# Five more raw chunk slots for a streamed transformer block, and a different place for the split of the turned rows

**Profile.** One profiled execution on the slowest core, in us unless ns is written; L12 is line 12 of the kernel. 1 busy time (PEld: TensorE's weight loads), 2 busy tenths in 40 slices (PEclk: granted clock), 3 DMA queues, 4 the chain that ended last, 5 costly groups with the idle time before them and its releaser, 6 DMA issues.

```text
span 348.0 us, 4328 instructions; the slowest of 8 cores (339.7 to 348.0 us)
## 1 busy us (share of the span) xinstructions
PE 325.2 (93%) x1731; PEld 272.2 (78%) x1731; DVE 245.7 (71%) x273; ACT 204.5 (59%) x250; POOL 11.4 (3%) x24
## 2 busy tenths in 40 slices
PE   0799999999999999999999999999999999999682
PEld 0588998875579989999889888888888888887572
DVE  0775585788595597876597746549989797869643
ACT  1871457317846665756448729366877767666612
POOL 3000101000000000000000000000200000000000
PEclk9999999899999999999999999999999999999988
DMA  4999992006709899997699993469999999999401
GB/s 74 367 338 325 335 298 99 1 0 163 201 0 259 261 286 334 249 324 219 200 302 309 287 294 99 146 180 283 320 337 339 331 339 330 337 336 342 154 0 60
DMA packets 13684, 82.26 MB, mean 236 GB/s; under 512 B 2144, under 2 KB 2144, under 8 KB 4576
## 3 DMA queue, kind: packets, MB, share of 16 engines
q1 hardware_dynamic: 13664, 81.99, 74.8%
HBM read 81.46 MB, written 0.52 MB: 236 GB/s over the span
## 4 chain that ended last, share of the span: by engine, by line
PE 65%; issue 28%; DMA 2%; DVE 2%; ACT 1%; POOL 1%; SPq 0%; POOLq 0%; DVEq 0%; ACTq 0%
PE PS L1063 16%; PE PS L1065 16%; PE PS L1064 16%; PE PS L1071 9%; DMA raw<-xt 2%; PE PS L1241 2%; PE PS L1083 1%; PE PS L1358 1%; PE PS L1084 1%; POOL cols L409 1%; PE PS L1304 1%; PE PS L1267 1%; PE PS L1148 1%; PE PS L1097 0%; ACT sf L498 0%
## 5 line engine op out<-in xcount | busy, mean ns | idle before, releaser
L690 DVE TENSOR_TENSOR rlo<-raw,rhi 128x2048 fp32r<-128x2048 f32 x61 | 138.6, 2287 | 27.3 <-ACT rhi L423 27.1
L423 ACT ACTIVATE rhi<-raw 128x2048 fp32r<-128x2048 f32 x61 | 116.3, 1915 | 28.1 <-PE PS L1065 10.6
L1063 PE MATMUL PS<-rhi,THL 128*128 128x512 f32 (+1 forms) x144 | 55.8, 388 | 0.0
L1065 PE MATMUL PS<-rhi,THL 128*128 128x512 f32 (+1 forms) x144 | 55.0, 382 | 0.0
L1064 PE MATMUL PS<-rlo,THL 128*128 128x512 f32 (+1 forms) x144 | 55.0, 382 | 0.0
L1065 PEld LDWEIGHTS PS<-rhi,THL 128*128 128x128 f32 x144 | 27.0, 188 | 5.8
L1064 PEld LDWEIGHTS PS<-rlo,THL 128*128 128x128 f32 x144 | 27.1, 188 | 5.4
L1063 PEld LDWEIGHTS PS<-rhi,THL 128*128 128x128 f32 x144 | 27.1, 188 | 5.4
L1063 PE MATMUL PS<-rhi,WKH 128*128 128x512 f32 x64 | 27.0, 421 | 0.0
L1065 PE MATMUL PS<-rhi,WKL 128*128 128x512 f32 x64 | 26.3, 411 | 0.0
L1064 PE MATMUL PS<-rlo,WKH 128*128 128x512 f32 x64 | 26.2, 410 | 0.0
(11 more groups left out here) (204 smaller groups left out, 581.1 us busy)
## 6 DMA issues: line engine op xcount, KB each, us to landing
raw<-gate SPq DMA_DIRECT2D x11, 1024.0 KB, 9.5
raw<-up SPq DMA_DIRECT2D x11, 1024.0 KB, 10.2
raw<-down SPq DMA_DIRECT2D x11, 1024.0 KB, 13.4
raw<-xn SPq DMA_DIRECT2D x4, 1024.0 KB, 15.4
raw<-wog SPq DMA_DIRECT2D x4, 1024.0 KB, 9.2
raw<-wv SPq DMA_DIRECT2D x4, 1024.0 KB, 11.5
raw<-mk SPq DMA_DIRECT2D x4, 1024.0 KB, 12.9
raw<-wout SPq DMA_DIRECT2D x4, 1024.0 KB, 7.5
```

The lines of the kernel that those rows point to most:

```text
L423: sc.activation(rhi[HSLOT[m]][:, :], raw[SLOT[m]][:, :], ACT.Copy).then_inc(hi_ready, 1)
L690: v.tensor_tensor(rlo[SLOT[m]][:, :], raw[SLOT[m]][:, :], rhi[HSLOT[m]][:, :].bitcast(F32), ALU.subtract).then_inc(lo_ready, 1)
L1063: mm(dst, wh, xh, start=first and k == 0, stop=False)
L1065: ins = mm(dst, wl, xh, start=False, stop=last and k == len(tiles) - 1)
```

**Old kernel.**

| what | value |
|---|---|
| time, median of 3 (lowest, highest) | 348.23 us (347.94, 350.97) |
| profiled execution: its own time, span of its slowest core | 350.75 us, 348.0 us |
| spans of the 8 cores | 339.7 to 348.0 us |
| mean granted TensorE clock of the cores | 0.986 to 0.998 |
| busy: TensorE, VectorE, ScalarE | 93%, 71%, 59% |
| read from HBM, mean rate | 81.46 MB, 236 GB/s |

**Task.**

```python
def reference(x, mem, ...):                 # S = 1024 rows, D = 1024, fp32
    memn = rmsnorm(mem, norm_mem)           # 256 memory rows
    h = x + mlstm_mix(rmsnorm(x, norm_mix), ...)       # 4 heads, causal
    h = h + cross_attn(rmsnorm(h, norm_x), memn, x_w_q, x_w_kv, x_w_o)
    h = h + swiglu(rmsnorm(h, norm_ffn), f_w_gate, f_w_up, f_w_down)
    return rmsnorm(h, norm_final)

def swiglu(xn, w_gate, w_up, w_down):       # D_FF = 2816
    return (jax.nn.silu(xn @ w_gate) * (xn @ w_up)) @ w_down
```

**Patch.** Five slots of 8 KB per partition are added to the ring. They lie in memory that earlier stages use: one behind the turned rows' own region, and two each in regions last read by the memory-value products and by cross attention. The table of slots treats each as held until a given chunk has been used (`wv` 3, `mv` 3, `xo` 0). ScalarE splits the turned rows ahead of the chunk at distance four, and no longer behind it; VectorE likewise.

```diff
-def slot_table(plan, uses, slots):
-
-    held, slot, last = [-1] * slots, [], []
+def slot_table(plan, uses, slots, late=()):
+
+    held, slot, last = [-1] * slots + [uses.index(chunk) for chunk in late], [], []
     for chunk in plan:
         s = min(range(slots), key=lambda i: held[i])
...
-    SLOT, LAST = slot_table(PLAN, USES, NR)
+    LATE = (("wv", 3), ("mv", 3), ("mv", 3), ("xo", 0), ("xo", 0))
+    SLOT, LAST = slot_table(PLAN, USES, NR, LATE)
...
-        for i in range(NR):
-            at = take(4 * CHUNK)
+        ring_at = [take(4 * CHUNK) for _ in range(NR)]
+        area = take(32768 + 32832 + 32768 + 16640)
+        a1, a2 = area + 16384, area + 32768
+        a3 = a2 + 32832
+        a4 = a3 + 32768
+        ring_at += [area + 8 * FT * P, a2 + 16448, a2 + 16448 + 8192, a3, a3 + 8192]
+        assert 8 * FT * P + 4 * CHUNK <= 32768
+        for i, at in enumerate(ring_at):
             raw.append(sb_at(f"raw{i}", [P, CHUNK], at))
             rlo.append(sb_at(f"rlo{i}", [P, CHUNK], at, F32R))
...
-        raw_loaded = [sem(f"raw_loaded{i}") for i in range(NR)]
+        raw_loaded = [sem(f"raw_loaded{i}") for i in range(NR + len(LATE))]
...
             for b in range(NB):
                 w = ff_width(b)
-                hi_to(ff_chunks("gate", b)[-1] + AHEAD)
+                hi_to(ff_chunks("gate", b)[-1] + AHEAD - (1 if b else 0))
                 if b:
                     a_split(b - 1)
+                    hi_to(ff_chunks("gate", b)[-1] + AHEAD)
...
                 if b:
-                    lo_to(ff_chunks("gate", b)[-1] + AHEAD)
+                    lo_to(ff_chunks("gate", b)[-1] + AHEAD - 1)
                     a_lo_part(b - 1)
```

More of the change, by code:

```diff
@@ L131, in build_block @@
         PRE = W + HALO
[L132 to L135, removed]
         KF = sb_at("KF", [P, H, W], area)
```

**After the run.** Change in run time: -0.58%.

The changed kernel took 348.38 us against 350.11 us of the kernel before, as medians of 20 runs each; the ratio is 0.9942 with a 95% interval of 0.9918 to 0.9966. By the ratio that is 0.6% faster, where 1.3% and a time of 341.5 to 346.8 us were forecast.

A forecast was written before the change was run, and what follows sets the result against it. TensorE bounds feed-forward, but at the end waits for turned rows behind late loads. Wait 4.7 plus clock 1.7 us gave 6.4 off 350.75 (about 344.4); 4 to 5 off the 348.23 median: 343.7 us, range 341.5 to 346.8.

The forecast's parts named there:

- What bounds the end: End of the feed-forward stage: TensorE stands 4.24 us for turned rows behind late down chunks; 4.7 us on the slowest core.
- the fall of the clock: After TensorE's wait at the end: granted clock 0.83 for 10 us, about 1.7 us more.
- The two down chunks that it took for the last: End, ScalarE: waits 2.13 and 1.37 us for them to land; only behind them come the turned rows' two halves.
- the loads would run up to five chunks ahead: Feed-forward loads: five more slots let them run up to five chunks ahead, some 13 to 16 us.
- the new order costs nothing: End: splitting turned rows one chunk earlier takes a 1.9 us copy from ahead of them; no work is added.
- The sum: Profiled execution: 4.7 + 1.7 = 6.4 us off 350.75, about 344.4; for the median, 4 to 5 us off 348.23.
- the way to no gain: End: loads at their limit, split copies wait on four rounded slots, clock still falls; only about 1 us returns, 347.2 us.

**Why the prediction missed: dead slots, and a split whose new place helps only while loads are late.**

**What bounds the end: right.** The prediction said that in the last blocks TensorE stands for the turned rows' rest, which comes late behind down chunks whose loads are late, and that loads which run further ahead would end this wait and the fall of the clock behind it. The two down chunks that it took for the last are two of the last three: a third is copied behind the turned rows. With the five slots made live and the old order of the splits kept, the kernel took 343.52 us against 349.98, ratio 0.984 (0.9803 to 0.9877). On no core did TensorE wait for these rows; on the slowest it was busy for 10.00 us of 10 from 320 to 330 at a granted clock of 1.00. From the first product of the last gate block to the last product every core took 14.56 us, where it was 16.46 to 20.31 us (called the end from here on).

The Trainium skill's "Perfetto Trace Analysis" (Optimization Strategy, under Identifying Performance Opportunities) says that a gap which repeats on the engine that should be saturated can mean too little SBUF or PSUM for the next tile. These runs agree in part: the gap stood once on most cores, at the end, 2.0 to 4.7 us in all, and was gone with five more live buffers.

**That the loads would run up to five chunks ahead: wrong, and the step that failed.** The five slots are never filled. The slot table holds thirteen entries, but its search runs over the first eight only, so every chunk keeps its old slot and its old wait. The group of the last three loads started 14.1 us ahead of the last block's first product after the change, 14.9 us before it. With only the slots added, old order of splits, the ratio was 1.0007 (0.9975 to 1.0038) and the wait for the turned rows' rest stayed at 1.7 to 3.8 us. With the search running over all thirteen entries the group started 28.3 us ahead, 13.4 us more, which is what was forecast for five chunks (13 to 16 us). The line of the search was in view before the change was timed; the prediction took the longer table for a longer ring.

**The main cause of the measured 0.6%: the new order of the splits, which trades one wait for a shorter one.** With the new order alone, on the old ring, TensorE's waits are those of the whole change: the wait for the turned rows' rest, 2.0 to 4.7 us over the cores before, is gone or at most 0.7 us, and TensorE waits 1.9 to 2.6 us for the gated rows (1.7 to 2.4 with the whole change). In the mean of the cores these waits at the end shrink from 3.19 to 2.19 us with the whole change, and the end from 18.71 to 17.54 us. Neither comes from the dead slots: with these alone the end took 19.39 us, with the new order alone 17.62.

This accounts for 1.2 us of the 2.0 us that 0.58% of 350.11 us are. The rest is not located, and in time the order alone was not shown to carry the gain: it gave 0.9985 (0.9962 to 1.0008) against 0.9942 (0.9918 to 0.9966) of the whole change. The two were not run side by side at full clock; side by side on a chip with a lower granted clock they took the same time, 368.57 and 368.79 us, but there both were slower than the kernel before. A scatter larger than the gain lies at the start: TensorE's first wait took 7.2 to 11.3 us over the cores in the trace of the kernel before, and 10.6 to 12.3 us with the new order alone, whose code there is the same.

**That the new order costs nothing: wrong.** The prediction told it as a copy of 1.9 us taken from ahead of the turned rows, and gave no price for what the copy then delays. But the copy does not vanish; it goes behind the turned rows. ScalarE then stands for the turn with a chunk in hand, VectorE does two chunk remainders in a row (4.49 us) instead of one (2.29 us) before it can form the last gated rows, and TensorE stands 1.7 to 2.4 us for these. With live slots the new order took 16.40 us for the end on every core and the old one 14.56 us: it costs 1.84 us once the loads are in time.

**The sum.** It was 4.7 us of stall and 1.7 us of clock, 6.4 us for the slowest core of one execution, and 4 to 5 us were taken for the median. With live slots and the old order 1.6% of 349.98 us came back, 5.6 us. On the core that the sum was read from, the end took 20.31 us, 5.75 us more than without a stop: 4.24 us of it were the long wait, which leaves 1.5 us for the clock; 0.48 us of the 4.7 were lost earlier. So the stall and the clock were sized about right, though the clock fell on five cores of eight only; the change did not reach the late loads behind both.

**That the way to no gain would be rounded slots and copies at their limit: not what happened.** Live slots in the old order, with the four rounded slots unchanged, ran the end without a stop. What that rival foresaw, a clock that still falls, came on three cores (0.70 to 0.81 over 5 us), but behind loads that had not moved.

**What to carry to other kernels.**

When buffers are added, look at the issue times of the loads against the work that uses them: if the lead has not grown, the buffers are not in use, whatever was allocated. When a wait is shortened by moving work behind it, follow the moved work to its own reader: here a copy that left the way of one product stood in the way of the next. And make such an order only against the state that the kernel will be in; it shortened the end by about 1 us while loads were late and cost 1.84 us once they were not.

**What was not expected.**

One chip granted less than full clock to all eight cores (0.88 to 0.92 in the runs of the ratio with the whole change and the new order alone), and there the whole change was 0.8% slower (1.0083, 1.0046 to 1.0121), where it is 0.6% faster at 0.99. The traces show half of the reason. On this chip the granted clock was 0.81 to 0.89 from 320 to 340 us, and with either kernel ScalarE waited for no load on any core from 240 us on; at 0.99 it waited 4.0 to 14.0 us for them on each. So the loads keep up, which is the state in which the new order costs 1.84 us at the end. That this is why the time grew is argued, not shown: the kernel before was not traced on that chip.

From 300 to 310 us all eight cores moved 329 to 343 GB/s before and after the change, and 333 to 347 GB/s with live slots. So live slots hardly load faster; they start sooner. By the Trainium skill's "DMA: Bandwidth & Descriptors" (Specifications) the HBM limit of a core is about 358 GB/s, a stack's rate divided over two cores. The trace is just below it here, but not everywhere: with the whole change, core 0 moved 372 GB/s in the slice of 8.6 us that begins at 128.9 us.
